# Two changes of order in a second attention: merging products between the last pair's turnings, and a rotated key's evacuation ahead of a reciprocal

## What was changed

In VectorE's program, the evacuation of the rotated key's product moves from behind the scaling of the key norm to ahead of the wait for the key norm's root, and goes to the buffer `rott` in place of `T[4]`. In TensorE's program, merging products stand between the last pair's turnings, one ahead of each; one stands between the last turning and the weighting, and two between the weighting and the last merge. `keep_clock(11, 3)`, matmuls whose results are not used, is gone.

```diff
                 norm_scaled("nq", k, lambda k: lat[:, k, :], lambda k: vcol("q_norm_g_2", k), rstd[:])
+            dve.wait_ge(s_mm, gRope.n0 + 1)
+            V.tensor_tensor(rott[NOPE:P, :], ps[NOPE:P, gRope.bank(0), :], CSe[NOPE:P, :], ALU.mult).then_inc(s_ev, 1)
             dve.wait_ge(*N("nkv", "root", 1))
             own.done(V.reciprocal(Vf[:], Vf[:]))
...
-            dve.wait_ge(s_mm, gRope.n0 + 1)
-            V.tensor_tensor(T[4][NOPE:P, :], ps[NOPE:P, gRope.bank(0), :], CSe[NOPE:P, :], ALU.mult).then_inc(s_ev, 1)
             dve.wait_ge(s_ev, gRope.b0 + 1)
-            own.done(V.tensor_copy(T[5][NOPE:QKD, :], T[4][QKD:P, :]))
-            own.done(V.tensor_tensor(Kp[NOPE:QKD, 0, :], T[4][NOPE:QKD, :], T[5][NOPE:QKD, :], ALU.add))
+            own.done(V.tensor_copy(T[5][NOPE:QKD, :], rott[QKD:P, :]))
+            own.done(V.tensor_tensor(Kp[NOPE:QKD, 0, :], rott[NOPE:QKD, :], T[5][NOPE:QKD, :], ALU.add))
...
-            for k in range(M_PAIRS - 2):
-                merge(k)
             for i in range(TB):
+                merge(i)
                 m_turn(M_PAIRS - 1, i)
+            merge(M_PAIRS - 4)
+            m_weigh(M_PAIRS - 1)
+            merge(M_PAIRS - 3)
             merge(M_PAIRS - 2)
-            m_weigh(M_PAIRS - 1)
-            keep_clock(11, 3)
             merge(M_PAIRS - 1)
```

## The computation

```python
proj = h @ w_in                      # x_rnn, q_lat, kv_lat, k_rope, g_rnn, g_mla
y_rnn = rg_lru(causal_dwconv(x_rnn, conv_w, conv_b), ...)
q = (rmsnorm_2(q_lat, q_norm_g) @ w_uq).reshape(B, S, 16, 64 + 32)      # the last 32 rotated
kv = (rmsnorm_2(kv_lat, kv_norm_g) @ w_ukv).reshape(B, S, 16, 64 + 64)  # keys, values
k_r = broadcast(rotary(k_rope, positions))                              # one for all 16 heads
k = concatenate([k_nope, k_r])
y_mla = causal_block_attention(q, k, v)                                 # softmax(q k) v
merged = sigmoid(g_rnn) * (y_rnn @ w_proj_rnn) + sigmoid(g_mla) * (y_mla @ w_proj_mla)
x = x + gate1 * (merged @ w_out)
```

## Baseline

| | |
|---|---|
| time, median of 3 runs | 1566.78 us (1564.92 to 1567.75) |
| profiled execution: its own time, its span | 1564.34 us, 1562.5 us |
| busy share of the span: PE, DVE, ACT, POOL | 96%, 51%, 37%, 42% |
| granted TensorE clock, 882 to 889 us | 1.00 |
| the same, 893 to 895, 895 to 897, 897 to 899 us | 0.50, 0.50, 0.51 |
| the same, 899 to 906 us | 1.00 |
| the same, each stretch from 1058 to 1114 us | 1.00 |

### Profiler output for the unedited kernel

One profiled execution on the slowest core, in us unless ns is written; L12 is line 12 of the kernel. 1 busy time (PEld: TensorE's weight loads), 2 busy tenths in 40 slices (PEclk: granted clock), 3 DMA queues, 4 the chain that ended last, 5 costly groups with the idle time before them and its releaser, 6 DMA issues.

```text
span 1562.5 us, 21763 instructions
## 1 busy us (share of the span) xinstructions
PE 1498.8 (96%) x7339; PEld 1194.5 (76%) x7339; DVE 793.1 (51%) x1252; ACT 579.3 (37%) x934; POOL 657.7 (42%) x314
## 2 busy tenths in 40 slices
PE   7999889999999999999999899999999999999997
PEld 6777747778888888888777687666787888888886
DVE  5362185554343524865796513664556655654121
ACT  3423364432322323322893324553333222332222
POOL 4333354434444444434324344533443444444342
PEclk9999989999999999989999999999999999999998
DMA  5523320354555555524233225200332333333322
GB/s 143 158 81 90 96 80 19 103 173 151 174 155 175 155 168 162 155 56 111 69 85 101 64 84 95 40 29 28 90 96 71 94 94 94 99 102 88 99 87 90
DMA packets 285177, 160.27 MB, mean 103 GB/s; under 512 B 44930, under 2 KB 272770, under 8 KB 285114
## 3 DMA queue, kind: packets, MB, share of 16 engines
q1 hardware_dynamic: 285114, 159.46, 35.4%
HBM read 156.78 MB, written 5.80 MB: 104 GB/s over the span
## 4 chain that ended last, share of the span: by engine, by line
PE 48%; issue 34%; POOL 11%; DVE 3%; ACT 3%; DMA 1%; POOLq 0%; ACTq 0%; SPq 0%; DVEq 0%
PE ps L1905 13%; PE ps L1907 13%; PE ps L1906 13%; POOL WL L644 11%; PE ps L2369 2%; PE ps L2166 1%; PE ps L2380 1%; PE ps L2393 1%; PE ps L2195 1%; PE ps L2181 1%; PE ps L2239 1%; ACT LP L923 0%; ACT WH L755 0%; DVE UL L1586 0%; ACT LP L1164 0%
## 5 line engine op out<-in xcount | busy, mean ns | idle before, releaser
L644 POOL TENSOR_TENSOR WL<-Wraw,WH 128x1024 fp32r<-128x1024 f32 (+2 forms) x239 | 572.9, 2398 | 824.4 <-ACT WH L755 824.4
L1905 PE MATMUL ps<-actH,WH 128*128 128x512 f32 x1256 | 501.3, 399 | 17.0 <-POOL WL L644 6.7
L755 ACT ACTIVATE WH<-Wraw 128x1024 fp32r<-128x1024 f32 (+2 forms) x239 | 246.1, 1031 | 729.6 <-PE ps L1907 708.4
L1907 PE MATMUL ps<-actH,WL 128*128 128x512 f32 x1256 | 491.6, 391 | 0.0
L1906 PE MATMUL ps<-actL,WH 128*128 128x512 f32 x1256 | 491.1, 391 | 0.0
L1905 PEld LDWEIGHTS ps<-actH,WH 128*128 128x128 f32 x1256 | 237.2, 189 | 79.0 <-issue 14.1
L1907 PEld LDWEIGHTS ps<-actH,WL 128*128 128x128 f32 x1256 | 237.0, 189 | 50.6
L1906 PEld LDWEIGHTS ps<-actL,WH 128*128 128x128 f32 x1256 | 237.2, 189 | 50.2 <-issue 2.9
L1905 PE MATMUL ps<-UH,WH 128*128 128x512 f32 x576 | 228.0, 396 | 7.8 <-DVE T L1759 4.1
L1907 PE MATMUL ps<-UH,WL 128*128 128x512 f32 x576 | 225.4, 391 | 0.0
L1906 PE MATMUL ps<-UL,WH 128*128 128x512 f32 x576 | 225.3, 391 | 0.0
(11 more groups left out here) (272 smaller groups left out, 1477.4 us busy)
## 6 DMA issues: line engine op xcount, KB each, us to landing
Wraw<-in_w_ff SPq DMA_DIRECT2D x64, 512.0 KB, 4.0
Wraw<-in_w_in SPq DMA_DIRECT2D x56, 512.0 KB, 3.9
wada<-in_w_ada SPq DMA_DIRECT2D x64, 384.0 KB, 4.2
Wraw<-in_w_up SPq DMA_DIRECT2D x44, 512.0 KB, 3.7
Wraw<-in_w_down SPq DMA_DIRECT2D x16, 448.0 KB, 3.6
Wraw<-in_w_proj_rnn SPq DMA_DIRECT2D x16, 320.0 KB, 3.1
Wraw<-in_w_proj_mla SPq DMA_DIRECT2D x8, 512.0 KB, 3.8
Wraw<-in_w_out SPq DMA_DIRECT2D x8, 512.0 KB, 3.7
```

Source lines behind the costliest of these rows:

```text
L644: nc.gpsimd.tensor_tensor(WL[slot][:, 0:kts, :], Wraw[slot][:, 0:kts, :], WH[slot][:, 0:kts, :].bitcast(F32), ALU.subtract).then_inc(s_lo, 1)
L755: A(WH[slot][:, 0:kts, :], Wraw[slot][:, 0:kts, :], ACT.Copy).then_inc(s_hi, 1)
L1905: MM(o, wh, ah, start=first, stop=False)
L1907: return MM(o, wl, ah, start=False, stop=last)
```

## Timing with the edit

The kernel needs nearly the same time, 0.33% less.

| | before | after |
|---|---|---|
| time, median of 8 runs each | 1567.18 us (1564.92 to 1569.10) | 1562.2 us (1560.04 to 1564.77) |
| ratio after / before, 95% interval | | 0.9967 (0.9957 to 0.9977) |
| profiled execution: its own time, its span | 1564.34 us, 1562.5 us | 1564.77 us, 1562.8 us |

The change takes about 5.2 us off (3.6 to 6.7 us). The profiled execution after is the longest of its eight, and the one before was shorter than each of its eight, so their spans hide the gain; stages have to be compared instead, start to start. Ahead of the change the profile after is 3.50 us late, because of falls of the clock that the kernel before has too, at other places from execution to execution.

What follows compares the result with a forecast made beforehand. TensorE, busy for 96% of the span, was taken to bound the kernel. 1566.8 us less 5.8 (rotated key) and 3.5 (merges) gave 1557.5 us, between 1555.0 and 1561.5 us.

Steps and rivals of the forecast that it cites:

- 5.8 us of gain from the rotated key: Recurrent projection: with the rotated key evacuated earlier, the third block's bank is ready at 896.9 instead of 902.7 us.
- 3.5 us from the merges: Merges between the turnings: 2.72 us of clock-keeping matmuls go, 1.04 us of waits are hidden, 0.3 us is taken off.
- That TensorE would no longer wait 4.08 us for the rotated key's bank: Second recurrent-projection block: the 0.69 us evacuation fits VectorE's 1.01 us idle time, so the block starts at about 888.8 us.
- That everything behind it on VectorE would only move up by 0.7 us, so that the third block would wait 1.2 us: First block's evacuation moves up 0.7 us, ending at about 896.8 us; TensorE waits 1.2 us before the third block.
- That the clock would hold behind the third block's wait: Recurrent projection: the new 1.2 us wait was thought too short to lower TensorE's clock, as 3.10 us later lowered nothing.
- Hiding the turnings' waits: Last pair's turnings: three TensorE waits of 0.35 us between them hidden behind merging products of 1.37 us, worth 1.04 us.
- the 0.3 us allowed: Merges: 0.3 us taken off the gain for more changes between turning and merging.
- That TensorE's later wait of 3.10 us, for the low parts of the merging projection's next weights, costs no clock: After the merges: the 3.10 us wait for the next low weights starts earlier, stays as long and lowers no clock.

## Review

### Why the prediction was wrong

Forecast was 1557.5 us, 5.8 us of gain from the rotated key and 3.5 us from the merges. Measured were 1562.2 us against 1567.18 us, outside the range given (1555.0 to 1561.5 us). The main cause: with TensorE's first wait gone, GpSimd's next low parts came about 7 us earlier and held up the VectorE operations that stand ahead of the first recurrent-projection block's evacuation, for 2.6 us; the third block needs that block's bank, so TensorE waited 3.74 us there in place of the forecast 1.2 us, and its clock fell. So the rotated key's edit brought next to nothing. Alone it took 1568.12 us against 1567.30 us (ratio 1.0004, 0.9995 to 1.0013), and nearly all of the gain is the merges'.

- **That TensorE would no longer wait 4.08 us for the rotated key's bank: right.** The evacuation (0.69 us) went into VectorE's idle time, and the second recurrent-projection block started right behind the first.
- **That everything behind it on VectorE would only move up by 0.7 us, so that the third block would wait 1.2 us: this is the step that failed.** The chain of copies and subtractions ahead of the first block's evacuation was taken at its durations of before. It had been quick because GpSimd stood idle beside it: TensorE's wait held the weight slots, and GpSimd's next low parts came only when VectorE was through. With TensorE running, the slots came free earlier and GpSimd ran in the middle of that chain; one copy took 1669 ns in place of about 420 and one subtraction 2019 ns in place of about 690. These 2.6 us made the wait 3.74 us. The profile before had shown the price, at an earlier place: of three such subtractions at 886.2 to 888.8 us one took 2057 ns, beside GpSimd's operation at 886.44 us. With the whole change and GpSimd's two operations cut to 0.56 and 0.46 us, three copies took 1.47 us and two subtractions 1.29 us (2.57 and 2.63 us with the change, 1.31 and 1.29 us before), the wait was 1.30 us, and the kernel took 1558.03 us.
- **That the clock would hold behind the third block's wait: so it was in the one profile with a wait of 1.30 us, but the wait was 3.74 us.** The granted clock fell to 0.50 behind it (904 to 906 us), as it had behind the 4.08 us wait of before. The third block took 8.5 us (902.97 to 911.50 us) in place of 6.8. Of the forecast 5.8 us, 2.6 went to the longer wait and 1.7 to the clock, which leaves the 1.5 us that the trace shows. With the whole change and the first block evacuated ahead of the copies, neither wait nor fall was left, and the kernel took 1555.23 us, 12.1 us under before.
- **The merges, 3.5 us: right in mechanism, somewhat too small.** The stage became 4.0 us shorter. Hiding the turnings' waits was put at 1.04 us, the three idle times in brackets; from start to start the turnings took 1.86 us less (3.72 to 1.86 us). The clock-keeping matmuls were worth 2.48 us rather than 2.72 us. What remains to 4.0 us is a cost of about 0.35 us for changing between turning and merging, close to the 0.3 us allowed. Alone this edit took 1561.97 us against 1567.30 us (ratio 0.9969, 0.9957 to 0.9981).
- **That TensorE's later wait of 3.10 us, for the low parts of the merging projection's next weights, costs no clock: only in some executions.** The clock held behind it in the profile before and fell in the profile after, for 1.6 us. Matmuls without a use put into that wait took the kernel with the key's edit alone from ratio 1.0004 to 0.9986, and the kernel before to 0.9991. That such falls eat the remaining 1.5 us of the key's edit fits this, but the intervals overlap, and it is not shown; besides, the key's edit gained 1.7, 1.5 and 0.4 us in its stage in three profiles, so part of what is missing may never have been there.

The Trainium skill, "GPSIMD Engine Reference", section "Key points", says that GpSimd shares its SBUF interfaces with VectorE and contends with VectorE instructions that have two SBUF inputs or run in a 2-port mode. The trace agrees for the subtraction of two SBUF tensors, which was held for 1.33 us (2019 ns in place of 693), and for the rotated key's evacuation, which has one input in PSUM and took its 0.69 us at 885.35 us though GpSimd was at work from 884.77 us for 1.98 us. The copy, held for 1.25 us, has one SBUF input, so it would be the second case; no view here shows its mode.

### What to carry to other kernels

When an edit ends a wait of the bottleneck engine, ask what that wait had held back. Here it held the weight slots, and so it kept GpSimd away from a VectorE chain that frees the next bank; the durations of that chain in the trace before were durations without a neighbour. List the operations between the moved one and the next release, place what GpSimd will then do, and look in the trace before for the same kinds of operation beside GpSimd: here it had a subtraction of 2057 ns among others of about 690. Or put the evacuation that the bottleneck engine waits for ahead of that chain, which here brought 7 to 8 us beyond the change itself.

### What the runs showed of the hardware

- A VectorE copy or subtraction in SBUF that starts while GpSimd works on its low parts ends shortly after GpSimd does. In the profile after, the copy of 32x512 that starts at 897.41 us takes 1.67 us and ends 0.3 us after GpSimd's operation (897.12 us, 1.67 us); the copies on either side of it took 0.42 us. The subtraction of 128x512 that starts at 900.17 us takes 2.02 us and ends 0.5 us after GpSimd's (900.08 us, 1.57 us). It is one instruction that pays, not all by a share: the copy and the subtraction that began just before GpSimd's operations kept their 0.42 and 0.69 us.
- Not every VectorE operation in SBUF pays: the reciprocal at 886.34 us started while GpSimd was at work (until 886.75 us) and took 3.35 us, as did the one at 879.86 us, beside which GpSimd stood idle.
- The granted clock fell behind each of the six waits of 3.74 or 4.08 us in the recurrent projection and not behind the one of 1.30 us. Behind the 3.10 to 3.12 us wait of the merging projection it fell in two of six profiles. Behind a wait of 2.94 to 3.00 us ahead of the change it fell in six of eight profiles, among them the one after, but not in the one before. Behind the wait of 1.94 or 1.95 us ahead of the next-to-last weighting it fell in one of eight, that of the kernel with GpSimd's low parts thinned (0.50 from 1070 to 1072 us), for 1.6 us. So the length of a wait alone did not decide it. The wait of 2.94 us in the profile after:

```profile
822.38 0.79 PE L1905 MATMUL ps<-actH,WH 128*128 128x512 f32 x1 [2.94 <-POOL WL L644]
```

- A fall costs a varying amount: the block behind it took 8.5 us in the profile after and 9.7 us in the one before, against 6.8 us at full clock. Three profiles with the same wait of 3.74 us gave 40.81, 41.05 and 42.16 us for its stage, so one profile gives the price of such a stage no better than within some 1.5 us.
